# Row sums from a column of ones, and differential values in two 16-bit parts

### What does this kernel compute?

```python
def gqa_attention(q, k, v):                       # per block of 128 queries
    s = einsum('bqkgd,bskd->bkgqs', qb, k) * scale
    p = softmax(s, axis=-1)
    return einsum('bkgqs,bskd->bqkgd', p, v)

def diff_attention(q1, q2, k1, k2, v, lam):       # per block of 128 queries
    p = softmax(s1, axis=-1) - lam * softmax(s2, axis=-1)
    return einsum('bhqs,bshe->bqhe', p, v)        # then rms_norm(o_d) * gain

x = x + concat([o_g, o_d]) @ w_out
x = x + (silu(gate) * up) @ w_down                # gate, up = split(rms_norm(x) @ w_gate_up)
```

### Which lines change?

The weights and values of the grouped heads stay in 16-bit parts, but the stored values get two more columns for each head, ones in the high part and zeros in the low part. The product is 65 columns wide, and its last column is the sum of the row. The exponentials of the grouped steps no longer accumulate it. VectorE takes the reciprocal from the product in PSUM and scales the first head; ScalarE scales the second one. The unit of the values is now applied when the transposed mix is read.

The 32-bit differential values are scaled and split into two 16-bit parts in the same memory (each tile is written one tile before the one it is read from). Their peak goes through DRAM to all partitions as the grouped one does; the maxima, the scale and the parts are made during the value projection and in the grouped steps. The map of a differential step is copied out in two 16-bit parts, the high one by ScalarE and the low one by VectorE, and the product has three terms a block. The diff, cut to its core:

```diff
+MAP_SCALE = 2.0 ** 6
+DV_SCALED_AT = 11
+DV_SPLIT_AT = 14
+HDS = HD + 2
...
-            v = sb("v", [P, T, 640], F32, attn)
-            kv_hi = sb("kv_hi", [P, T, P], F16, attn)
-            kv_lo = sb("kv_lo", [P, T, P], F16, attn)
+            kv = sb("kv", [P, T, P], F32, attn)
+            dv = sb("dv", [P, T + 1, DIFF_V], F32, attn)
...
+            kv_hi = sb("kv_hi", [P, T, 2 * HDS], F16, attn)
+            kv_lo = sb("kv_lo", [P, T, 2 * HDS], F16, attn)
...
+        dv16 = dv[:, :, :].rearrange("p t c -> p (t c)").bitcast(F16).rearrange("p (t s c) -> p t s c", s=2, c=DIFF_V)
...
+                pool.memset(kv_hi_heads[:, :, :, HD:HDS], 1.0).then_inc(ones_ready.sem, 1)
+                pool.memset(kv_lo_heads[:, :, :, HD:HDS], 0.0).then_inc(ones_ready.sem, 1)
...
+                pool.wait_ge(dv_peak_done.sem, dv_peak_done.at(l, 0))
+                pool.dma_start(dv_peaks[at(l), :].rearrange("o p -> p o"), dv_peak[:, :]).then_inc(dv_sent.sem, 16)
                 for p in range(4):
+                    if p == 1:
+                        pool.wait_ge(dv_sent.sem, (l + 1) * 16)
+                        if l:
+                            pool.wait_ge(dv_step.sem, dv_step.at(l - 1, 0))
+                        pool.dma_start(dv_all[:, :], row(dv_peaks[l, :])).then_inc(dv_back.sem, 16)
...
+                if e < GROUPED:
+                    act.activation(prob[:, b, h, 0:S], bank[:, 2 * b + h, 0:S], ACT.Exp,
+                                   bias=neg_max[:, b, h:h + 1]).then_inc(exp_done.sem, 1)
+                    return
                 act.activation(prob[:, b, h, 0:S], bank[:, 2 * b + h, 0:S], ACT.Exp, bias=neg_max[:, b, h:h + 1],
                                accum_out=row_sum[:, t, h:h + 1]).then_inc(exp_done.sem, 1)
...
-                               ACT.Copy, scale=1.0 if gqa else sub_gain[:, :]).then_inc(mixT_hi_done.sem, 1)
+                               ACT.Copy, scale=kv_unit[:, :] if gqa else sub_gain[:, :]).then_inc(mixT_hi_done.sem, 1)
...
                 probT_high(l, e, t, 1)
+                if 0 <= e - DV_SPLIT_AT < T:
+                    diff_values_high(l, e - DV_SPLIT_AT)
+                if e:
+                    take_second(l, e - 1, (t - 1) % T)
+
+            def diff_values_high(l, t):
+
+                if t == 0:
+                    act.wait_ge(dv_scaled.sem, dv_scaled.at(l, 0))
+                else:
+                    act.wait_ge(dv_lo_done.sem, dv_lo_done.at(l, t - 1))
+                act.activation(dv16[:, t, 0, :], dv[:, t + 1, :], ACT.Copy,
+                               scale=dv_scale[:, :]).then_inc(dv_hi_done.sem, 1)
+
+            def map_high(l, e, t):
+
+                nk = seq_of(t)[1] // P
+                act.wait_ge(pT_tr[0].sem, pT_tr[0].at(l, e))
+                act.activation(probT16[:, t % 2, 0, 0:nk, :],
+                               bank[:, BANK_PT + t % 2, 0:nk * P].rearrange("p (k q) -> p k q", q=P), ACT.Copy,
+                               scale=map_scale[:, :]).then_inc(map_hi.sem, 1)
...
+            def take_second(l, e, t):
+
+                act.wait_ge(mix_gqa.sem, mix_gqa.at(l, e))
+                act.activation(mix[:, t, HD:P], bank[:, BANK_O + t % 2, HDS:HDS + HD], ACT.Copy,
+                               scale=inv_sum[:, t, 1:2]).then_inc(mix_second.sem, 1)
...
                     mixT_high(l, *mixed_at(e), e == GROUPED, e)
+                map_high(l, e, t)
                 if e + 2 < STEPS:
                     for h in range(2):
                         exp(l, e + 2, (t + 2) % T, h)
...
+                take_second(l, GROUPED - 1, T - 1)
...
+                    if t < 4 and g == G_DV:
+                        diff_values_seen(l, t)
...
-            def map_copy(l, e, t):
+            def map_low(l, e, t):
 
                 nk = seq_of(t)[1] // P
                 b = t % 2
-                dve.wait_ge(pT_tr[0].sem, pT_tr[0].at(l, e))
-                dve.tensor_scalar(probT[:, b, 0:nk, :],
-                                  bank[:, BANK_PT + b, 0:nk * P].rearrange("p (k q) -> p k q", q=P), map_scale[:, :],
-                                  None, ALU.mult).then_inc(pT_done[0].sem, 1)
+                dve.wait_ge(map_hi.sem, map_hi.at(l, e - GROUPED))
+                dve.scalar_tensor_tensor(probT16[:, b, 1, 0:nk, :],
+                                         bank[:, BANK_PT + b, 0:nk * P].rearrange("p (k q) -> p k q", q=P),
+                                         map_scale[:, :], probT16[:, b, 0, 0:nk, :], ALU.mult,
+                                         ALU.subtract).then_inc(pT_done[0].sem, 1)
+
+            def diff_values_seen(l, t):
+
+                dve.wait_ge(v_done.sem, v_done.at(l, T + t))
+                dve.tensor_reduce(dv_part[:, t:t + 1], dv[:, t + 1, :], AX.X, ALU.max,
+                                  apply_absolute_value=True).then_inc(dv_seen.sem, 1)
+
+            def diff_values_peak(l):
+
+                dve.wait_ge(dv_seen.sem, dv_seen.at(l, T - 1))
+                if l:
+                    dve.wait_ge(dv_sent.sem, l * 16)
+                dve.tensor_reduce(dv_peak[:, :], dv_part[:, :], AX.X, ALU.max).then_inc(dv_peak_done.sem, 1)
+
+            def diff_values_scale(l):
+
+                dve.wait_ge(dv_back.sem, (l + 1) * 16)
+                dve.tensor_reduce(dv_unit[:, :], dv_all[:, :], AX.X, ALU.max).then_inc(dv_step.sem, 1)
+                dve.wait_ge(dv_step.sem, dv_step.at(l, 0))
+                dve.tensor_scalar(dv_unit[:, :], dv_unit[:, :], SMALLEST, VALUE_UNIT, ALU.max,
+                                  ALU.mult).then_inc(dv_step.sem, 1)
+                dve.wait_ge(dv_step.sem, dv_step.at(l, 1))
+                dve.tensor_tensor(dv_unit[:, :].bitcast(I32), dv_unit[:, :].bitcast(I32), exponent[:, :],
+                                  ALU.bitwise_and).then_inc(dv_step.sem, 1)
+                dve.wait_ge(dv_step.sem, dv_step.at(l, 2))
+                dve.reciprocal(dv_scale[:, :], dv_unit[:, :]).then_inc(dv_step.sem, 1)
+                dve.wait_ge(dv_step.sem, dv_step.at(l, 3))
+                dve.tensor_tensor(eps_root[:, :], eps_root[:, :], dv_scale[:, :], ALU.mult).then_inc(dv_scaled.sem, 1)
+
+            def diff_values_low(l, t):
+
+                dve.wait_ge(dv_hi_done.sem, dv_hi_done.at(l, t))
+                dve.scalar_tensor_tensor(dv16[:, t, 1, :], dv[:, t + 1, :], dv_scale[:, :], dv16[:, t, 0, :], ALU.mult,
+                                         ALU.subtract).then_inc(dv_lo_done.sem, 1)
...
             def take_product(l, e, t):
 
+                o = BANK_O + t % 2
+                dve.wait_ge(o_done.sem, o_done.at(l, e))
+                dve.reciprocal(inv_sum[:, t, :], bank[:, o, 0:2 * HDS].rearrange(
+                    "p (h d) -> p h d", d=HDS)[:, :, HD]).then_inc(inv_done.sem, 1)
                 dve.wait_ge(inv_done.sem, inv_done.at(l, e))
-                dve.wait_ge(o_done.sem, o_done.at(l, e))
-                dve.scalar_tensor_tensor(mix[:, t, :].rearrange("p (h d) -> p h d", d=HD),
-                                         bank[:, BANK_O + t % 2, 0:P].rearrange("p (h d) -> p h d", d=HD),
-                                         kv_out[:, :], spread(inv_sum[:, t, :], 2, HD), ALU.mult,
-                                         ALU.mult).then_inc(mix_gqa.sem, 1)
+                dve.tensor_scalar(mix[:, t, 0:HD], bank[:, o, 0:HD], inv_sum[:, t, 0:1], None,
+                                  ALU.mult).then_inc(mix_gqa.sem, 1)
...
                 probT_low(l, e, t, 0)
+                if e < 2:
+                    diff_values_seen(l, 4 + e)
+                if e == 2:
+                    diff_values_peak(l)
+                if e == DV_SCALED_AT:
+                    diff_values_scale(l)
+                if 0 <= e - 1 - DV_SPLIT_AT < T:
+                    diff_values_low(l, e - 1 - DV_SPLIT_AT)
                 if mixed_at(e):
                     mixT_low(l, *mixed_at(e), True)
                 row_max(l, e + 2, (t + 2) % T)
-                inverse_sums(l, e, t)
                 if e:
                     take_product(l, e - 1, (t - 1) % T)
...
-                map_copy(l, e, t)
+                map_low(l, e, t)
...
             def product(t, out, b, vcol, width, pair=False):
 
                 k0, S, _ = seq_of(t)
-                if pair:
-                    terms = [(k, a, i) for k in range(S // P) for a, i in ((0, kv_hi), (0, kv_lo), (1, kv_hi))]
-                    for n, (k, a, i) in enumerate(terms):
-                        last = pe.matmul(out, probT16[:, b, a, k, :], i[:, k0 // P + k, at(vcol, width)], start=n == 0,
-                                         stop=n == len(terms) - 1)
-                    return last
-                for k in range(S // P):
-                    last = pe.matmul(out, probT[:, b, k, :], v[:, k0 // P + k, at(vcol, width)], start=k == 0,
-                                     stop=k == S // P - 1)
+                high, low = (kv_hi, kv_lo) if pair else (dv16[:, :, 0, :], dv16[:, :, 1, :])
```

(79 more changed lines are left out.)

### Where does the old version spend its time?

One profiled execution on the slowest core, in us unless ns is written; L12 is line 12 of the kernel. 1 busy time (PEld: TensorE's weight loads), 2 busy tenths in 40 slices (PEclk: granted clock), 3 DMA queues, 4 the chain that ended last, 5 costly groups with the idle time before them and its releaser, 6 DMA issues. The chain is left out here.

```text
span 1759.9 us, 26876 instructions
## 1 busy us (share of the span) xinstructions
PE 1690.6 (96%) x10160; PEld 1235.3 (70%) x10160; DVE 1299.0 (74%) x2098; ACT 797.4 (45%) x1702; POOL 361.4 (21%) x526
## 2 busy tenths in 40 slices
PE   7999999999999999999999999999899999999998
PEld 6787667776676757676787876777666757575756
DVE  5688798777777767766557769986877777777564
ACT  4223776545434343334332338764545252525252
POOL 4412436440010101000024114463400101010001
PEclk9999999999999999999999999999999999999999
DMA  6373000202242424222134620002022424242222
GB/s 196 109 174 125 14 14 25 73 0 85 72 168 74 167 74 168 70 76 61 60 102 125 184 63 26 2 25 72 13 81 82 151 82 159 78 163 74 72 85 84
DMA packets 135424, 155.17 MB, mean 88 GB/s; under 512 B 5568, under 2 KB 97856, under 8 KB 135296
## 3 DMA queue, kind: packets, MB, share of 16 engines
q1 hardware_dynamic: 120240, 101.79, 20.0%
q0 software_dynamic: 14624, 50.09, 8.3%
q10 hardware_dynamic: 432, 1.57, 0.2%
HBM read 150.28 MB, written 3.15 MB: 87 GB/s over the span
## 5 line engine op out<-in xcount | busy, mean ns | idle before, releaser
L1949 PE MATMUL bank<-w_hi,hT_hi 128*128 128x512 f32 (+1 forms) x624 | 246.2, 395 | 12.2 <-DVE x L1724 7.0
L1951 PE MATMUL bank<-w_hi,hT_lo 128*128 128x512 f32 (+1 forms) x624 | 234.6, 376 | 0.0
L1950 PE MATMUL bank<-w_lo,hT_hi 128*128 128x512 f32 (+1 forms) x624 | 234.2, 375 | 0.0
L1949 PEld LDWEIGHTS bank<-w_hi,hT_hi 128*128 128x128 f32 x624 | 118.0, 189 | 48.3 <-DVE x L1724 10.5
L1128 ACT ACTIVATE stage<-bank,neg_max 128x512 f32<-128x512 f32 (+1 forms) x192 | 116.4, 614 | 47.2 <-PE bank L2034 40.2
L722 POOL DMA_DIRECT2D probe_f<-in_w_gate_up_dram x48 | 34.3, 715 | 503.5 <-DVE w_lo L1415 293.5
L1951 PEld LDWEIGHTS bank<-w_hi,hT_lo 128*128 128x128 f32 x624 | 118.1, 189 | 21.9
L1950 PEld LDWEIGHTS bank<-w_lo,hT_hi 128*128 128x128 f32 x624 | 118.4, 190 | 16.8
L2276 PE MATMUL bank<-half_hi,w_hi 128*128 128x384 f16 x368 | 120.0, 326 | 2.6 <-ACT stage L1053 2.6
L1575 DVE TENSOR_REDUCE neg_max<-bank 128x2 f32<-128x1024 f32 (+1 forms) x96 | 99.8, 1040 | 29.0 <-PE bank L1951 28.9
L2280 PE MATMUL bank<-half_hi,w_lo 128*128 128x384 f16 x368 | 120.0, 326 | 0.0
(11 more groups left out here) (251 smaller groups left out, 4587.1 us busy)
## 6 DMA issues: line engine op xcount, KB each, us to landing
probe_f<-in_w_gate_up_dram POOLq DMA_DIRECT2D x48, 512.0 KB, 6.1
x_raw<-in_w_gate_up_dram SPq DMA_DIRECT2D x44, 512.0 KB, 4.6
w_raw<-in_w_gate_up_dram SPq DMA_DIRECT2D x44, 512.0 KB, 4.9
w_raw<-in_w_in_dram SPq DMA_DIRECT2D x36, 512.0 KB, 3.7
w_raw<-in_w_down_dram SPq DMA_DIRECT2D x36, 512.0 KB, 3.8
probe_a<-in_w_gate_up_dram POOLq DMA_DIRECT2D x32, 512.0 KB, 5.6
w_raw<-in_w_out_dram SPq DMA_DIRECT2D x16, 512.0 KB, 3.7
probe_a<-in_w_gate_up_dram POOLq DMA_DIRECT2D x16, 256.0 KB, 4.5
```

The lines of the kernel that those rows point to most:

```text
L1949: pe.matmul(out, a_hi, b_hi, start=first, stop=False)
L1950: pe.matmul(out, a_hi, b_lo, start=False, stop=False)
L1951: return pe.matmul(out, a_lo, b_hi, start=False, stop=last)
```

### What were the times without the change?

| what | value |
|---|---|
| time, median of 3 | 1761.21 us (1761.15 to 1761.75) |
| profiled execution | 1761.92 us, span 1759.9 us |
| granted TensorE clock, mean | 0.997 |
| TensorE busy (matmul) | 1690.6 us, 96% |
| VectorE busy | 1299.0 us, 74% |
| ScalarE busy | 797.4 us, 45% |
| GpSimd busy | 361.4 us, 21% |

### Did it help?

New time over old: 1.0203, so slower.

The changed kernel takes 1797.30 us in the median of four executions (1795.70 to 1799.32), against 1761.48 us for the kernel before on the same chip: 35.8 us more, a ratio of 1.0203 with a 95% interval of 1.0185 to 1.0221. It is slower, as forecast, by three times the forecast 12 us and beyond the range.

A forecast was written before the change was run, and what follows sets the result against it. The prediction took VectorE to bound the grouped steps and TensorE the differential steps. Its terms, +9 +10 -7 = +12 us, gave 1773 us, range 1758 to 1787.

The forecast's parts named there:

- The split of the values: Grouped steps: low parts, maxima and scale operations add about 6 us per layer to VectorE, partly in idle time; +9 us.
- The hand-over: Grouped steps: ScalarE's half waits for VectorE and delays the next high part; some 0.2 us stall in 48 steps, +10 us.
- The cheaper product: Differential steps: 16-bit products save at most 0.23 us per long step, 9 us; running-sum waits take some back; -7 us.
- The fast rival: Grouped steps: ScalarE stays ahead, hand-over costs nothing, splits fall half into idle time; about 1756 us; chance of faster 0.20.

The follow-up runs named there:

- the grouped part alone: Changed kernel with row sums from the ones and second head on ScalarE, but differential values, maps and products in 32 bits as before: 1773.65 us, ratio 1.0081.

### Why was the prediction right in its direction and wrong in its size?

The forecast was 1773 us, slower by 12, as the sum of +9 us for splitting the values in the grouped steps, +10 us for handing the second head to ScalarE, and -7 us for the cheaper differential product. The kernel took 1797.3 us against 1761.5 us. The main cause is the grouped steps, where VectorE is the full engine: the stage grew from 63.9 and 65.2 us to 79.7 and 80.3 us in the two layers, about half by work put on VectorE and half by a ring of waits between VectorE and ScalarE. With both taken out again the stage was back at 65.1 and 65.2 us, and the kernel stood 8.7 instead of 35.8 us above the one before. The three terms below make 31.8 of the 35.8 us; the other 4 lie within what these times can tell apart.

*The split of the values, forecast +9 us, measured 15.7 us.* With the parts made in the value projection instead, and the scale left out, the kernel took 1778.96 us, 20.1 us above before. Two errors made the term small. VectorE's list came to 8.1 us in the first layer, not to 6: the six low parts 0.77 us each, two maxima 0.68 us each, and 2.1 us for the peak and the scale, of which one operation on a single column took 1.20 us. And a quarter was taken off for idle time that VectorE had. The grouped stages of the changed kernel were 8.3 and 8.1 us longer than those without the split, so none of it fell into idle time. Only with the hand-over taken out did some of it: there the split made the stages 6.8 and 6.7 us longer. I had not asked whether the idle time lay where the in-order list puts the new operations.

*The hand-over, forecast +10 us, measured 12.4 us.* The mechanism was right: ScalarE can't take its half before VectorE's is done, and writes the next high part only after it. With both heads taken by VectorE again the kernel took 1782.19 us, 23.4 above before, and VectorE's waits for the high part fell from 6.6 to 0.7 us in a layer. The forecast spread 0.2 us evenly over 48 steps. The steps show another form: six steps take 16.41 us before, 18.46 with the grouped part alone and 16.76 when VectorE takes both heads again, so the hand-over costs 1.70 us in six steps, 1.41 of them in three steps that hold a transposition of the mix or a short tile. TensorE's transposition now waits for ScalarE's half (7.0 us in a layer, where it waited 3.2 us for VectorE). That a short tile's subtraction (0.42 us, against 0.69 us for a long one) hides less of ScalarE's two instructions is argued, not shown. The move also bought VectorE next to nothing: 284 ns for half the width, 292 ns for all of it in the run that undid it.

*The cheaper product, forecast -7 us, measured +3.7 us.* This is the step that failed outright. The product's gain was priced well: 0.77 us from its first matmul to the next one's, against 0.99 us, where the forecast had 0.70 and 0.93; both were too low by about as much. What failed was the sentence that the added ScalarE copy only lengthens a way that has slack of most of a step. With this copy left out the differential stages took 91.5 and 91.4 us, against 94.5 and 96.7 us with it and 93.0 and 94.5 us before, and the kernel fell by 6.7 us; so the copy is what turned the gain into a loss.

It did this by way of TensorE's clock: with the copy TensorE was not idle longer in the first of these stages (7.3 us ahead of the output projection's matmuls, 7.5 without), but busy 87.17 instead of 83.98 us, at a mean granted clock of 0.96 instead of 1.00. In the second layer it was 88.81 instead of 83.94 us, at 0.95 instead of 1.00. These 3.2 and 4.9 us account for the 3.0 and 5.3 us between the stages.

Intervals between ScalarE's copies of the product, for the 24 steps of the first layer, show where:

```
interval (us)            1     7    13      11    12    19     the other 17
before                3.82  3.90  3.88    5.44  3.85  4.43        60.50
changed               4.18  4.17  4.16    6.23  4.59  5.75        57.64
without the copy      3.67  3.86  3.77    5.51  4.03  4.43        58.47
```

In seventeen of them the gain stands, 2.9 us. Three lose 0.3 us each: there ScalarE also splits q and k, and the copy comes on top (three more such intervals, among the seventeen, lose 0.2 us each). Three lose 2.9 us together: there TensorE waits for a chunk of weights or for the running sum, and then works at the lower clock. In the changed kernel (a stretch and its length, busy time of TensorE's matmuls, weight loads, VectorE, ScalarE and GpSimd, TensorE's clock) the wait for the chunk looks like this:

```profile
310.00:312.00 2.00, 0.77 (x6) 0.28 (x4) 1.88 (x4) 2.00 (x8) 2.00 (x2) 1.00 0.01 4
312.00:314.00 2.00, 1.02 (x4) 0.86 (x5) 1.39 (x4) 0.40 (x2) 1.82 (x4) 1.00 0.01 4
314.00:316.00 2.00, 2.00 (x15) 1.70 (x14) 0.26 (x1) 0.77 (x2) 2.00 (x2) 0.58 0.79 254
316.00:318.00 2.00, 2.00 (x12) 1.14 (x9) 0.23 (x1) 1.65 (x8) 1.46 (x3) 0.56 0.09 9
```

and with the copy left out, at the same step:

```profile
310.00:312.00 2.00, 0.36 (x3) 0.20 (x2) 1.70 (x4) 1.26 (x3) 1.92 (x3) 1.00 0.00 0
312.00:314.00 2.00, 2.00 (x17) 1.68 (x17) 0.60 (x2) 0.23 (x1) 1.90 (x3) 1.00 0.56 109
314.00:316.00 2.00, 1.40 (x14) 0.84 (x11) 0.88 (x2) 1.82 (x8) 1.92 (x2) 1.00 0.40 154
```

ScalarE, full with the copy, is at 1.26 of 2 us without it. TensorE waits 2.21 us in one piece with it and 1.64 and 0.60 us in two without, and only the first wait is followed by a stretch near half the clock. In that stretch the same product took 1.41 us instead of 0.77. The product's 0.22 us in 32 long steps, and half of it in 16 short ones, make 9 us; even without the copy just 4.6 of them came through, because a faster TensorE meets the running sum that VectorE adds and the weight chunk earlier (waits of 5.0 and 2.2 us in the first layer, where they were 3.5 and 1.5 us). Part of the 4.6 is again the clock's: in the second layer the kernel before had 0.98 in this stage. So the forecast's 7 us did not come through even without the copy.

*The fast rival.* It said that ScalarE, freed of two accumulator reads per grouped step, would stay far enough ahead to hide the hand-over. ScalarE did have the time; it spent it waiting, 10.3 us in a layer, since its order held it at VectorE's half.

*What stays open.* Leaving the copy out takes away both its time on ScalarE and VectorE's wait for it, so the run doesn't tell which of the two lengthened TensorE's single waits, and no run keeps the copy with the clock whole. A long wait alone doesn't decide the clock: without the copy one of 2.27 us in the first layer was followed by no lower clock. The granted clock in the grouped steps fell to 0.91 and 0.92 with the whole change. With the grouped part alone it was 1.00 in the first layer, and the stage still grew by 7.4 us. With the hand-over undone and the split kept it was 0.98 and 0.97, and the stage stood 8.0 and 6.7 us above before. What these leave of the 15.8 and 15.1 us is 0.4 and 1.3 us, so the clock explains little of the grouped steps. The run without the map's copy, whose grouped steps are the same, agrees: they had a clock of 0.96 and were still 79.0 and 79.8 us long.

### What carries over to other kernels?

Where an engine is full in a stage, price every operation that is put there at its whole length, and weigh an added copy on another engine also by what else stands in that engine's order, not by the slack of its own result alone. Don't split one short evacuation over two engines when the second must wait for the first and then feeds the first again: half the width saved 8 ns of 292, and the ring cost 1.7 us in six steps. A cheaper matmul is worth only what the next wait of TensorE allows; look which wait comes next before counting it, and look at the granted clock behind that wait: here TensorE was busy 3.2 and 4.9 us longer in the two differential stages for the same matmuls.

### What did the runs show that was not expected?

An operation on a single column took 1.20 us. It is the bitwise AND by which VectorE makes the scale; on VectorE and GpSimd of the changed kernel:

```profile
221.00 2.36 POOL L819 TENSOR_TENSOR w_lo<-w_raw,w_hi 128x1024 fp32r<-128x1024 f32 x1
...
221.99 0.15 DVE L1729 TENSOR_SCALAR dv_unit<-dv_unit 128x1 f32<-128x1 f32 x1
222.18 1.20 DVE L1732 TENSOR_TENSOR dv_unit<-dv_unit,exponent 128x1 int32<-128x1 int32 x1
```

It ends at 223.38, and GpSimd's long subtraction of two SBUF tiles at 223.36. The same operation on the grouped values, with GpSimd idle, takes 0.16 us, and so do the one-input operations beside it. In the second layer it took 1.21 us, again beside such a GpSimd instruction. The Trainium skill's page "SBUF — State Buffer", section "Who interferes with whom", says that a VectorE instruction with two SBUF inputs contends with a GpSimd instruction that reads SBUF, that the shared ports are an exclusive lock, and that issue order decides who blocks. The trace agrees: GpSimd's instruction started first, and the two ends lie 0.02 us apart.

The other is that a lower clock followed gaps in TensorE's work, in a stage that had kept it whole. In the first layer's grouped steps after the change, by stretches of 2 us (columns as above):

```profile
224.00:226.00 2.00, 0.58 (x13) 0.58 (x13) 1.91 (x6) 1.20 (x4) 1.56 (x3) 0.90 0.63 209
226.00:228.00 2.00, 1.58 (x14) 1.14 (x12) 1.67 (x4) 1.09 (x4) 0.00 (x0) 0.50 0.14 53
228.00:230.00 2.00, 2.00 (x10) 1.39 (x10) 0.71 (x2) 1.01 (x2) 0.00 (x0) 0.50 0.00 0
230.00:232.00 2.00, 2.00 (x20) 1.47 (x17) 1.81 (x4) 1.22 (x3) 0.00 (x0) 0.50 0.00 0
232.00:234.00 2.00, 2.00 (x19) 1.34 (x18) 1.28 (x4) 1.65 (x4) 0.00 (x0) 0.90 0.00 0
```

VectorE, late from the scale operations, holds TensorE up (busy 0.58 of 2 us), and for the next six the clock is at its lower level, 1.2 instead of 2.4 GHz. The kernel before had 1.00 throughout this stage. The Trainium skill's page "TensorE: Matmul & The Clock Gate", section "What's actually happening", says that the clock is gated by how busy TensorE has been of late; these rows agree.
